# A triangular inverse by levels: its transposed copy from a transpose and a ScalarE copy in place of a product and a subtraction

### What is the reference?

```python
a_kk = jnp.where(strict, jnp.einsum('bhncd,bhnsd->bhncs', k_beta, k) * decay, 0.0)
t_inv = lax.linalg.triangular_solve(eye + a_kk, jnp.broadcast_to(eye, a_kk.shape),
                                    left_side=True, lower=True, unit_diagonal=True)
u = jnp.einsum('bhncs,bhnse->bhnce', t_inv, v_beta)
w = jnp.einsum('bhncs,bhnsd->bhncd', t_inv, k_beta * jnp.exp(g)[..., None])
```

### What was edited?

X is made in levels 1 to 5 from the updated T, by a PE transpose (one instruction for a tile) and an ACT copy from PSUM; level 6 still makes it by product and subtraction. ACT does the copies of a level behind the gate pieces of that level. The core of the diff:

```diff
+    def turns_by(p, lvl, b):
+
+        return 3 * (LEVELS - 1) * p + 3 * lvl + b + 1
...
-            for b in range(3):
-                act.wait_ge(x_turned, 3 * p + b + 1)
-                act.activation(Xm[b][:, :, :], bank[X_BANK[b]][:, 0:batch_n[b] * P].rearrange("p (c n) -> p c n", n=P), ACT.Copy).then_inc(x_copied, 1)
+            def copy_x(lvl):
+
+                for b in range(3):
+                    act.wait_ge(x_turned, turns_by(p, lvl, b))
+                    act.activation(Xm[b][:, :, :], bank[X_BANK[b]][:, 0:batch_n[b] * P].rearrange("p (c n) -> p c n", n=P), ACT.Copy).then_inc(x_copied, 1)
+
+            copy_x(0)
             gates_to(rows_by(p, "front"))
             for lvl in range(1, LEVELS):
                 gates_to(rows_by(p, f"lvl{lvl}"))
+                if lvl < LEVELS - 1:
+                    copy_x(lvl)
...
-            dve.wait_ge(xp_mm[b], 6 * p + lvl)
-            if lvl == 1:
-                dve.wait_ge(x_copied, 3 * p + b + 1)
+            if lvl == LEVELS - 1:
+                dve.wait_ge(xp_mm[b], p + 1)
+                dve.tensor_tensor(Xm[b][:, :, :], Xm[b][:, :, :], bx[:, 0:n * P].rearrange("p (u n) -> p u n", n=P), ALU.subtract).then_inc(x_upd[b], 1)
             else:
-                dve.wait_ge(x_upd[b], 6 * p + lvl - 1)
-            dve.tensor_tensor(Xm[b][:, :, :], Xm[b][:, :, :], bx[:, 0:n * P].rearrange("p (u n) -> p u n", n=P), ALU.subtract).then_inc(x_upd[b], 1)
-            if lvl < LEVELS - 1:
                 dve.wait_ge(tp_mm[b], 5 * p + lvl)
...
             def level_y(lvl, b):
-                if lvl == 1:
-                    pe.wait_ge(x_copied, 3 * p + b + 1)
-                else:
-                    pe.wait_ge(x_upd[b], 6 * p + lvl - 1)
-                    pe.wait_ge(t_upd[b], 5 * p + lvl - 1)
+                pe.wait_ge(x_copied, turns_by(p, lvl - 1, b))
...
             def level_xt(lvl, b):
                 pe.wait_ge(y_masked[b], 6 * p + lvl)
-                for i in range(batch_n[b]):
-                    last = pe.matmul(part(bank[X_BANK[b]], i), Tm[b][:, i, :], Ym[b][:, i, :], start=True, stop=True)
-                last.then_inc(xp_mm[b], 1)
-                if lvl < LEVELS - 1:
+                if lvl == LEVELS - 1:
+                    for i in range(batch_n[b]):
+                        last = pe.matmul(part(bank[X_BANK[b]], i), Tm[b][:, i, :], Ym[b][:, i, :], start=True, stop=True)
+                    last.then_inc(xp_mm[b], 1)
+                else:
                     for i in range(batch_n[b]):
                         last = pe.matmul(part(bank[Y_BANK[b]], i), Ym[b][:, i, :], Tm[b][:, i, :], start=True, stop=True)
                     last.then_inc(tp_mm[b], 1)
...
                 level_xt(lvl, 1)
+                if lvl < LEVELS - 1:
+                    turn_t(lvl, 0)
                 level_xt(lvl, 2)
+                if lvl < LEVELS - 1:
+                    turn_t(lvl, 1)
+                    turn_t(lvl, 2)
```

More of the change, by code:

```diff
@@ L1542, in _, with turn_t @@
             following = p < PAIRS - 1
-            def turn_t(b):
-                pe.wait_ge(t_made, 3 * p + b + 1)
+            def turn_t(lvl, b):
+                if lvl == 0:
+                    pe.wait_ge(t_made, 3 * p + b + 1)
+                else:
+                    pe.wait_ge(t_upd[b], 5 * p + lvl)
                 for i in range(batch_n[b]):
@@ L1551, in _ @@
             pe.wait_ge(exponents, 4 * p + 3)
-            turn_t(0)
+            turn_t(0, 0)
             gate_rows(ROWS_FRONT // 4)
             pe.wait_ge(exponents, 4 * p + 4)
-            turn_t(1)
+            turn_t(0, 1)
             pe.wait_ge(decays, 4 * p + 2)
             def level_y(lvl, b):
-                if lvl == 1:
-                    pe.wait_ge(x_copied, 3 * p + b + 1)
-                else:
-                    pe.wait_ge(x_upd[b], 6 * p + lvl - 1)
-                    pe.wait_ge(t_upd[b], 5 * p + lvl - 1)
+                pe.wait_ge(x_copied, turns_by(p, lvl - 1, b))
                 for i in range(batch_n[b]):
@@ L1584, in _ @@
                 if lvl == 1:
-                    turn_t(2)
+                    turn_t(0, 2)
                 if lvl > 1:
@@ L1609, in _ @@
                     else:
-                        pe.wait_ge(x_upd[1 + j], 6 * p + 6)
+                        pe.wait_ge(x_upd[1 + j], p + 1)
                         rhs = bv[:, j, 2, :]
@@ L1619, in _ @@
                     if s == 0:
-                        pe.wait_ge(x_upd[0], 6 * p + 6)
+                        pe.wait_ge(x_upd[0], p + 1)
                         norm_sums(p + 1, 0)
```

### Where does the old version spend its time?

The page is one execution under the profiler, slowest core; times in us unless marked ns, Lnnn a source line. Parts: engine busy times, 40 slices in busy tenths (PEclk is TensorE's granted clock), DMA queues, the critical chain, the costliest instruction groups (busy, mean ns, idle before and its releaser), DMA issues.

```text
span 1335.6 us, 16766 instructions; the slowest of 8 cores (1320.4 to 1335.6 us)
## 1 busy us (share of the span) xinstructions
PE 1133.4 (85%) x6686; PEld 970.2 (73%) x6686; DVE 1028.8 (77%) x1270; ACT 643.1 (48%) x905; POOL 77.8 (6%) x120
## 2 busy tenths in 40 slices
PE   0522999999999977988988989989986999999995
PEld 0322789999999956977877878868775777777774
DVE  3578658899987958677777877868877888888883
ACT  0401755544443456125144134147666776767662
POOL 0000000132211111000000000000000000000000
PEclk9955999998998997999999999999998999999997
DMA  9999486999999799144143242159995999999992
GB/s 292 338 316 339 150 278 214 278 301 311 303 302 289 251 295 304 33 158 162 70 154 128 95 175 76 66 190 313 333 314 190 314 345 336 337 337 338 338 339 84
DMA packets 47325, 326.83 MB, mean 245 GB/s; under 512 B 5632, under 2 KB 5632, under 8 KB 9744
## 3 DMA queue, kind: packets, MB, share of 16 engines
q1 hardware_dynamic: 42192, 306.59, 68.8%
q0 software_dynamic: 5056, 19.17, 4.7%
HBM read 320.50 MB, written 5.24 MB: 244 GB/s over the span
## 4 chain that ended last, share of the span: by engine, by line
PE 37%; DVE 26%; DMA 24%; ACT 8%; issue 4%; SPq 0%; POOL 0%; DVEq 0%; ACTq 0%; POOLq 0%
DMA raw<-in_wstream_dram 14%; DVE w_lo L860 11%; PE bank L1291 8%; PE bank L1292 8%; PE bank L1293 8%; DVE ada_acc L838 6%; DMA raw<-in_adastream_dram 5%; ACT w_hi L476 5%; DMA raw<-in_mostream_dram 5%; PE bank L1572 3%; PE bank L1576 2%; PE bank L1322 2%; PE bank L1566 1%; DVE conv L994 1%; DVE ada_acc L852 1%
## 5 line engine op out<-in xcount | busy, mean ns | idle before, releaser
L476 ACT ACTIVATE w_hi<-raw 128x1024 fp32r<-128x1024 f32 x408 | 412.8, 1053 | 371.0 <-DMA raw<-in_wstream_dram 262.5
L860 DVE TENSOR_TENSOR w_lo<-raw,w_hi 128x1024 fp32r<-128x1024 f32 x408 | 485.5, 1228 | 120.5 <-ACT w_hi L476 119.0
L1291 PE MATMUL bank<-w_hi,h_hi 128*128 128x512 f32 x416 | 180.4, 434 | 32.4 <-DVE w_lo L860 23.2
L838 DVE SCALAR_TENSOR_TENSOR ada_acc<-raw,csilu,ada_acc 128x2048 f32<-128x2048 f32 x75 | 176.1, 2348 | 31.7 <-DMA raw<-in_adastream_dram 29.5
L1291 PE MATMUL bank<-act_hi,w_hi 128*128 128x264 f32 (+1 forms) x640 | 186.5, 291 | 1.8 <-DVE w_lo L860 1.8
L1293 PE MATMUL bank<-act_lo,w_hi 128*128 128x264 f32 (+1 forms) x640 | 182.8, 286 | 0.0
L1292 PE MATMUL bank<-act_hi,w_lo 128*128 128x264 f32 (+1 forms) x640 | 182.6, 285 | 0.0
L1292 PE MATMUL bank<-w_hi,h_lo 128*128 128x512 f32 x416 | 169.1, 407 | 0.0
L1293 PE MATMUL bank<-w_lo,h_hi 128*128 128x512 f32 x416 | 168.9, 406 | 0.0
L1291 PEld LDWEIGHTS bank<-w_hi,h_hi 128*128 128x128 f32 x416 | 81.3, 195 | 67.2 <-DVE w_lo L860 31.5
L1291 PEld LDWEIGHTS bank<-act_hi,w_hi 128*128 128x128 f32 x640 | 123.9, 194 | 3.0 <-issue 1.9
(11 more groups left out here) (292 smaller groups left out, 1722.1 us busy)
## 6 DMA issues: line engine op xcount, KB each, us to landing
raw<-in_wstream_dram SPq DMA_DIRECT2D x172, 1024.0 KB, 8.5
raw<-in_adastream_dram SPq DMA_DIRECT2D x80, 1024.0 KB, 9.4
raw<-in_mostream_dram SPq DMA_DIRECT2D x32, 1024.0 KB, 8.7
raw<-in_adalast_dram SPq DMA_DIRECT2D x8, 1024.0 KB, 4.9
xs<-in_xT_dram POOLq DMA_DIRECT2D x1, 4224.0 KB, 44.7
dn_d<-conv POOLq DMA_DIRECT2D x16, 256.0 KB, 7.4
dm_raw<-in_unit_masks_dram POOLq DMA_DIRECT2D x1, 2560.0 KB, 17.2
k_in<-dn_d POOLq DMA_DIRECT2D x8, 256.0 KB, 4.8
```

The lines of the kernel that those rows point to most:

```text
L476: act.activation(w_hi[q % 4][:, :], raw[pos % 4][:, half * PIECE:(half + 1) * PIECE], ACT.Copy).then_inc(hi_done, 1)
L838: dve.scalar_tensor_tensor(out=acc[:, :], in0=src[:, :], scalar=csilu[:, m:m + 1], in1=acc[:, :], op0=ALU.mult, op1=ALU.add).then_inc(ada_ ...
L860: dve.tensor_tensor(w_lo[q % 4][:, :], raw[POS_W[w] % 4][:, half * PIECE:(half + 1) * PIECE], w_hi[q % 4][:, :].bitcast(FP32), ALU.subtrac ...
L1291: pe.matmul(out, a_hi, b_hi, start=first, stop=False)
```

### What were the times without the change?

| | before |
|---|---|
| time, median of 3 runs | 1345.84 us (1343.23 to 1351.79) |
| profiled execution, span of its slowest core | 1335.6 us |
| PE busy | 1133.4 us (85%) |
| PE weight loads busy | 970.2 us (73%) |
| DVE busy | 1028.8 us (77%) |
| ACT busy | 643.1 us (48%) |
| share of the chain that ended last | PE 37%, DVE 26%, DMA 24%, ACT 8%, issue 4% |

### What did the forecast say?

In the levels PE and DVE nearly alternate and were taken as the limit. Stops less savings gave +11 us a pair, +45 us for four, and the lower clock +12 us: 1400 us, range 1380 to 1418 us.

### Faster or slower?

Slower: a run takes 4.1% more time than it did.

| | before | after |
|---|---|---|
| time, median | 1345.72 us (4 runs, 1343.23 to 1351.79) | 1403.12 us (4 runs, 1401.58 to 1405.23) |
| ratio after to before, 95% interval | | 1.041 [1.035, 1.047] |
| profiled execution, span of its slowest core | 1335.6 us | 1403.5 us |
| instructions on PE / DVE / ACT | 6686 / 1270 / 905 | 6486 / 1210 / 965 |
| PE busy / DVE busy / ACT busy | 1133.4 / 1028.8 / 643.1 us | 1134.8 / 994.8 / 672.9 us |

The change made the kernel 57 us slower.

A forecast was written before the change was run, and what follows sets the result against it.

The forecast's parts named there:

- 1.0 to 1.5 us less for a level that waits for nothing: Levels 1 to 5: some 2.2 us of PE against 1.2 us, three DVE subtractions fewer; 1.0 to 1.5 us less per level.
- a stop of PE after levels 1 and 3 of each pair: PE waits for ACT's X copy behind a gate piece whose transfer is issued late; 7.5 and 10.1 us, eight stops.
- 7.5 us after the low piece that ends level 1 had begun: PE's restart after level 1: 1.1 (low part) + 4.7 + 1.0 (a piece) + 0.6 (first copy), 7.5 us.
- 10.1 us after that of level 3: PE's restart after level 3: 1.1 + 1.3 + 6.1 + 1.6, 10.1 us.
- -0.9 us by the first mark: PE's start after level 1 in the kernel before, by the same mark as the 7.5 us: about -0.9 us.
- the transfer after level 3: Gate piece transfer issued after the adaLN half at 661.84, ACT starting at 667.97; entered as 6.1 us.
- 1 us to the stop after level 3 for the copy of a finished gate block: After level 3 the gate copy on ACT stands behind the three X copies: about 1 us more.
- 1.5 us for the lower clock behind each stop: After PE's idle time the clock falls: some 1.5 us for each of eight stops, +12 us.
- 6 + 1.5 and 9 + 1.5 us: Growth of the level steps with the stops after levels 1 and 3: about 6 and 9 us, plus 1.5 us clock each.
- 4 us a pair: The other levels of a pair, those without a stop, give back about 4 us.

### Why was the prediction right, and where its terms were off?

The main cause: ACT works through its queue in order, and in each pair two of the gate pieces that stand ahead of the X copies wait for a transfer which cannot be issued before the level has ended. PE waited for the copies eight times, 63.7 us in all; in the kernel before it never waited there. With that wait alone added to the kernel before, without any transposes, PE waited 66.4 us in eight stops and the kernel took 1416.5 us, against 1349 to 1368 us of the kernel before on the same chip. With the look-ahead of ACT cut from three pieces to one in levels 1 to 5, the transposes and X copies as changed and only the gate copy tied anew to its rows, the stops were gone and the kernel took 1322 us, a ratio of 0.980 [0.965, 0.996] to before.

That ScalarE's queue is strictly first in, first out is also what the Trainium skill says ("PSUM — Partial Sum Buffer", section "Engine vs sequencer instructions"). By that rule, the trace agrees: with their transposes started at 669.89, the copies ran at 676.74, right behind the piece that ended there.

The prediction was 1400 us (1380 to 1418), made of several steps:

- It took PE and DVE as the limit in the levels and expected 1.0 to 1.5 us less for a level that waits for nothing. Measured in the second pair: levels 2 to 5 of 8.6, 9.0, 9.0 and 9.4 us became 7.5 us each once the wait was out, so 1.1 to 1.9 us. Right; the 1.9 us, of level 5, holds a wait of 1.08 us for the gate copy, which PE had before and has no longer (four such waits, 4.2 us in all, in the kernel before).
- It expected a stop of PE after levels 1 and 3 of each pair because of the transfer. Right in place and number: eight stops.
- It let PE start again 7.5 us after the low piece that ends level 1 had begun, and 10.1 us after that of level 3. Measured in the four pairs: 7.7, 7.6, 9.1 and 7.6 us, and 10.8, 8.8, 8.9 and 8.8 us (second pair: 669.75 to 677.37 and 694.14 to 702.89, with waits of 6.9 and 8.1 us in them); the start before, put at -0.9 us by the first mark, was at -0.7 us (641.16 against 641.84). The first was right in three pairs. The second was too large in three, by the transfer after level 3: it was taken as 6.1 us from the row before, and after the change ACT began on its piece 4.7 us after the adaLN half had ended (695.28 + 1.28 to 701.30).
- It added 1 us to the stop after level 3 for the copy of a finished gate block on ACT. Wrong: level 4's gate rows did not wait for it. ACT made that copy at 708.58, and the rows which need it come in level 5, from 713.44, without a wait.
- It set 1.5 us for the lower clock behind each stop. In the second pair the 14 instructions of two Y batches took 3.35 and 3.30 us after the stops in place of 1.73, and after the first stop the first gate instructions up to 0.63 us in place of 0.40. That is some 2.4 us for the stop after level 1, where the term was too small, and 1.6 us for the one after level 3, where it was right.
- Stop, shorter work and clock together, it let the two levels behind the stops grow by 6 + 1.5 and 9 + 1.5 us. In the second pair they grew by 8.3 us each: the errors nearly cancel in the sum.
- It let the other levels give back 4 us a pair. In the second pair levels 3 and 5 gave 1.5 and 1.9 us, 3.4 together; what was left to come from level 1 did not appear. From the end of one pair's level 5 to the end of the next one's level 1 the three stretches took 61.0, 58.1 and 58.1 us against 57.2, 58.7 and 57.2 before, and with the look-ahead cut 57.9, 58.1 and 59.4.

The terms add up to 1403 us, which the prediction gave as 1400, and 1403 was measured. That it came so near is in part luck, since terms were off in both directions, and the sum was for four equal pairs: levels 2 to 5 grew by 19.1 us in the first pair, whose second stop lasted 10.1 us, and by 13.2, 15.2 and 13.8 us in the others. Between the two profiled executions the difference is 68 us, between the medians 57.

What the change was worth without its flaw: with the look-ahead cut, levels 2 to 5 of a pair took 30.0 us in place of some 36, in three of the pairs, and the kernel some 2% less. In the second pair PE was busy for 28.7 us of these levels in place of 34.0, and DVE for 21.9 in place of 28.9.

### What carries over to other kernels?

Before an operation that others wait for is put into an engine's queue, read what stands ahead of it, and above all what those entries wait for: ACT's waits of 10 and 18 us cost nothing while nobody waited for ACT; such a wait becomes the critical path as soon as a dependent operation queues up behind it. Here the look-ahead that was meant to keep transfers off the path put one onto it, because the transfer's start depended on the end of the very level whose result was queued behind it. Deferring the early entries to where their transfer has landed, or putting the urgent ones first, turned a loss of 4% into a gain of some 2% (intervals 0.965 to 0.996 and 0.970 to 0.998).

### What did the runs show of the hardware?

A short stop of PE can cost more than its length. In the kernel with the X copies ahead of ACT's gate pieces PE waited 2.19 us (662.69), and the next 14 instructions took 3.36 us where 1.73 us is usual. It need not: in the same kernel a stop of 2.27 us (755.68) was followed by the same 14 instructions in 1.83 us, with the full clock granted. What tells the two apart the runs do not show. The windows of the changed kernel around the stop after level 1 (us, then busy PE, PEld, DVE, ACT, POOL, then clock, DMA share, GB/s):

```profile
671.00:675.00 4.00, 0.00 (x0) 0.00 (x0) 0.00 (x0) 0.00 (x0) 0.00 (x0) 1.00 0.77 252
675.00:679.00 4.00, 1.63 (x7) 1.63 (x8) 0.00 (x0) 2.30 (x4) 0.00 (x0) 0.53 0.05 14
679.00:683.00 4.00, 4.00 (x19) 3.57 (x18) 1.25 (x2) 0.16 (x1) 0.00 (x0) 0.61 0.00 0
683.00:688.00 5.00, 4.68 (x43) 4.45 (x42) 3.60 (x6) 2.48 (x4) 0.00 (x0) 1.00 0.00 0
```

The clock was still granted in full in the first 4 us of the stop, fell to near the lower of its two levels (1.2 of 2.4 GHz) before PE resumed, and was full again after 683. What the lower clock costs falls on the work behind the stop. The Trainium skill ("TensorE: Matmul & The Clock Gate", section "Wait — 56ns, not 53.3ns?") gives 106.7 and 55.6 ns from start to start for 128 columns at the two levels, a ratio of 1.92; the 3.35 and 1.73 us here, a ratio of 1.94, agree with it. This is the main reason why PE's busy time in the levels did not fall, 305.0 to 305.4 us, though it had 184 instructions fewer: the Y products alone, 480 instructions in both kernels, were busy for 77.9 us in place of 64.1.
